# Paired-head attention: the spread of the two inverse row sums moves from TensorE's products to a GpSimd copy and one transpose

## The chip, the cores and the metric

The kernel runs on one core of a Trainium2 chip. The metric is the device time of one execution in microseconds, the median of several runs. Five engines work side by side on the core: PE (TensorE, matrix products), DVE (VectorE), ACT (ScalarE), POOL (GpSimd) and SP (SyncE, which here only issues DMAs). They meet at semaphores.

## The reference, cut to what matters

The program is two model blocks in a row. The change lies in the attention of the first block's second layer: 512 query rows, 768 keys, 16 query heads of 64 dimensions, 4 key and value heads.

```python
def attend(q_blk, k, v):
    s = jnp.einsum('bqkgd,bskd->bkgqs', q_blk, k, preferred_element_type=jnp.float32) * scale
    p = jax.nn.softmax(s, axis=-1).astype(v.dtype)
    return jnp.einsum('bkgqs,bskd->bqkgd', p, v)
...
out_lat = jnp.moveaxis(o, 0, 1).reshape(b, S, D_ATTN) @ out_w
```

The kernel does not divide the probabilities by their row sum. It multiplies the 64 outputs of a head by the inverse of the sum afterwards. The outputs stand there turned, with the dimensions on the partitions (head 0 on partitions 0 to 63, head 1 on 64 to 127) and the 128 query rows along the free axis, whereas the inverse sums stand with the query rows on the partitions, one number for each head. So every inverse has to be turned and repeated over 64 partitions.

## The kernel before, in words

`attend_pairs` (L3109) handles two heads and 128 query rows as one unit; there are 8 pairs of heads times 4 row tiles, so 32 units, numbered n = 0 to 31. Each engine has its own program, written out in order. A unit passes through these steps:

- PE `scores(n)` (L3179): 18 products of the halved queries and keys into three PSUM banks.
- DVE `maxima(n)`: the reduction over the scores (L3258), then a 128x2 multiplication by minus the scale (L3261).
- ACT `exponentials(n)`: two activations with their row sums (L3231).
- DVE `invert(n)`: the reciprocal of both row sums (L3266), which raises the semaphore `inverse`.
- PE `turn(n)`: twelve transposes of the probabilities (L3191), copied out of PSUM by ACT (L3238) and DVE (L3272). DVE copies two of the three banks when n is even and one when n is odd.
- PE `output(n)`: twelve products of the values and the turned probabilities (L3206), then the spread of the inverses: for each head one product of a broadcast 128x64 column and the identity (L3210). A float32 product shows as two records in the trace, so a unit has four records of L3210.
- DVE `scale_out(m)` for every second unit (L3279, L3281), ACT L3243 and DVE L3287 write the high and low parts of the result.

PE's order is scores(0), and then for every n: scores(n+1), turn(n), output(n-1). DVE's order is maxima(n+1), invert(n), the copies of turn n, and what leaves. `scores(n+2)` first waits for all copies of turn n, since it writes the same banks.

POOL's program in this stage has two parts. It splits the queries of pairs 1 to 7 (L3155, L3157) and the keys of three groups (L3152, L3154) into high and low parts, which PE needs from scores(4p) and scores(8g) on. Then `cut_ahead` (L3163, working at L151 and L134) splits the first four blocks of the next stage's weights, `attn_out_w`. It is the last thing that POOL does here.

The stage is one `Block`. At its end all five engines meet at a barrier; only then does the next stage begin (`project_add`, whose products have the line L728 and whose first row load is L1551).

Of the kernel before, what the change touches and what calls it, by code (L numbers as in the profile page):

```python
# [15 lines left out]
P = 128  # L16
# [3 lines left out]
NL, NC = LAT // P, CTX // P  # L20
# [7 lines left out]
HD = 64  # L28
# [3080 lines left out]
def attend_pairs(env, base, pairs, keys, scale, qT, q_parts, kT, k_parts):  # L3109
# [5 lines left out]
    ps = env.ps  # L3115
    kt = keys // P
    n_units = NL * len(pairs)
    with Stage(env, base) as st:
        prob = st.sb("probabilities", [P, 2, 2 * keys])
        pT = st.sb("probabilities_turned", [P, 2, 2 * keys])  # L3120
        whole = st.sb("outputs", [P, 2, 2 * P])
        stat = st.sb("row_stats", [P, 8, 4])
        middle, score, shift, exped = st.sem("shared_bank_half"), st.sem("scores"), st.sem("shifts_ready"), st.sem("exponentials")
        inverse, turned = st.sem("inverses_ready"), st.sem("banks_turned")
        pT_a, pT_v = st.sem("turned_copied_by_act"), st.sem("turned_copied_by_dve")
        outs, scaled, high, left = st.sem("outputs"), st.sem("outputs_scaled"), st.sem("outputs_high"), st.sem("outputs_left")
        queries, keys_ = st.sem("queries_halved"), st.sem("keys_halved")
        block = st.block()

        def spot(n, a, b):  # L3130

            return flat(ps[:, 3 * (n % 2):3 * (n % 2) + 3, :])[:, a:b]

        head = lambda r: slice(r * keys, (r + 1) * keys)
        one = lambda n, r, i: stat[:, 2 * (n % 4) + r, i:i + 1]
        by_act = lambda n: 1 + n % 2

        def copied(n):

            acts = sum(by_act(m) for m in range(n + 1))  # L3140
            return (pT_a, acts), (pT_v, 3 * (n + 1) - acts)

        @block.sync
        def _(sp):
            env.ring_.load_to(sp, len(env.ring_.ends) + SLOTS)

        @block.gpsimd
        def _(pool):
            for p in range(1, len(pairs)):
                if p % 2 == 0:  # L3150
                    g = p // 2
                    pool.tensor_copy(k_parts[0][:, g, :], kT[:, g, :])  # L3152
                    pool.drain()
                    pool.tensor_tensor(k_parts[1][:, g, :], kT[:, g, :], k_parts[0][:, g, :], ALU.subtract).then_inc(keys_, 1)  # L3154
                pool.tensor_copy(q_parts[0][:, p, :], qT[:, p, :])  # L3155
                pool.drain()
                pool.tensor_tensor(q_parts[1][:, p, :], qT[:, p, :], q_parts[0][:, p, :], ALU.subtract).then_inc(queries, 1)  # L3157
            env.ring_.cut_ahead(pool, [(slice(k, k + 2), slice(0, HALF)) for k in range(0, 8, 2)])

        @block.tensor  # L3160
        def _(pe):
            def scores(n):
                qs, ks = pairs[n // NL][0:2]  # L3163
                i = slice(n % NL * P, (n % NL + 1) * P)
                if n % NL == 0 and n:
                    pe.wait_ge(queries, n // NL)
                if n % (2 * NL) == 0 and n:
                    pe.wait_ge(keys_, n // (2 * NL))
                if n >= 2:
                    for sem, count in copied(n - 2):  # L3170
                        pe.wait_ge(sem, count)
                w = keys // 3
                for c in ((2, 2), (0, 1), (1, 0)):
                    for m, (x, y) in enumerate(((0, 0), (0, 1), (1, 0))):
                        for r in range(2):
                            a = c[r] * w
                            if (c[r], r, m) == (0, 1, 0):
                                pe.wait_ge(middle, n + 1)
                            mm = pe.matmul(spot(n, r * keys + a, r * keys + a + w), qs[r][x][:, i], ks[r][y][:, a:a + w],  # L3179
                                           start=m == 0, stop=m == 2, skip_group_check=True)  # L3180
                            if (c[r], r, m) == (2, 0, 2):
                                mm.then_inc(middle, 1)
                mm.then_inc(score, 1)

            def turn(n):
                for t in range(2 * kt):
                    if t == 0:
                        pe.wait_ge(exped, 2 * n + 1)
                    if t == 4:
                        pe.wait_ge(exped, 2 * n + 2)  # L3190
                    tr = pe.transpose(spot(n, t * P, (t + 1) * P), prob[:, n % 2, t * P:(t + 1) * P], env.ident[:])  # L3191
                    if t % 4 == 3:
                        tr.then_inc(turned, 1)

            def output(n):
                vs, m = pairs[n // NL][2], n // 2
                if n % 2 == 0 and m >= 2:
                    pe.wait_ge(scaled, m - 1)
                for sem, count in copied(n):
                    pe.wait_ge(sem, count)  # L3200
                a = n % 2 * P
                rows = [slice(r * HD, (r + 1) * HD) for r in range(2)]
                for t in range(kt):
                    for r in range(2):
                        b = r * keys + t * P
                        pe.matmul(ps[rows[r], 6 + m % 2, a:a + P], vs[t], pT[:, n % 2, b:b + P], start=t == 0, stop=t == kt - 1,  # L3206
                                  skip_group_check=True)
                pe.wait_ge(inverse, n + 1)
                for r in range(2):
                    mm = pe.matmul(ps[rows[r], 6 + m % 2, 2 * P + a:3 * P + a], one(n, r, 3).broadcast_to([P, HD]), env.ident[:],  # L3210
                                   start=True, stop=True, skip_group_check=True)
                if n % 2 == 1:
                    mm.then_inc(outs, 1)

            scores(0)
            for n in range(n_units):
                if n + 1 < n_units:
                    scores(n + 1)
                turn(n)
                if n >= 1:  # L3220
                    output(n - 1)
            output(n_units - 1)

        @block.scalar
# [872 lines left out]
def build(nc, ins, out):  # L4097
# [20 lines left out]
    with ExitStack() as es:  # L4118
# [117 lines left out]
        for p in range(QH // 2):  # L4236
            g = 2 * p // (QH // KVH)
            vs = [kv[:, t_, KVH * HD + g * HD:KVH * HD + (g + 1) * HD] for t_ in range(NT)]
            pairs.append(([tuple(x[b, p, :] for x in halved["q"]) for b in halves_],
                          [tuple(x[b, g, :] for x in halved["k"]) for b in halves_], vs, tuple(x[:, p, :] for x in oT)))  # L4240
        attend_pairs(env, AREA - 3 * SLOT + QH // 2 * LAT, pairs, TOK, HD ** -0.5, whole["q"], halved["q"], whole["k"], halved["k"])
        stream = expert_stream(env, 1)
        project_add(env, 2 * NL * D, X, oT, KD, gate=env.mod_dram[1, 0, 2 * D:3 * D], ahead=lambda sp: stream.load_to(sp, SLOTS + 2))
# [115 lines left out]
```

## Time and profile before

| what | value |
|---|---|
| median of 3 runs | 3410.76 us |
| lowest, highest run | 3409.8, 3413.1 us |
| span of the profiled execution | 3415.6 us |
| PE busy in the span | 3074.9 us, 90% |
| DVE, ACT, POOL busy in the span | 1344.1 us, 992.2 us, 848.0 us |
| this attention stage | 1660.3 to 1819.1 us in the profiled execution |

The median is the middle of the plain runs. The span is that of one further execution which the profiler recorded, 4.8 us above the median; the times in the trace are counted from its start. Idle time of an engine counts only where the work that ends a stage waits for it. The granted clock of TensorE is given as a share: 1.00 is 2.4 GHz and 0.50 is 1.2 GHz.

### The profile page before, as it was taken

What the parts mean: (1) busy time and instruction counts of PE and PEld (TensorE: products, weight loads), DVE (VectorE), ACT (ScalarE), POOL (GpSimd) and SP (SyncE); (2) the same over time, 40 slices, a digit from 0 to 9 for tenths busy, and PEclk for the clock granted to TensorE, in tenths of its full rate; (3) what the DMA queues carried; (4) which work ended last, traced back from release to release, by engine and by line L of the source; (5) the groups of instructions that cost most, each with busy time, mean ns of one, the idle gap of its engine ahead of it and who ended that gap; (6) DMA issues with size and microseconds to landing.
All of it is one profiled execution on the core that took longest, in us unless ns stands there. A gap on an engine that the chain in (4) does not pass through costs nothing. (4 is left out here: it accounts for less than half of the span.)

```text
span 3415.6 us, 41560 instructions
## 1 busy us (share of the span) xinstructions
PE 3074.9 (90%) x16557; PEld 1975.1 (58%) x16557; DVE 1344.1 (39%) x2157; ACT 992.2 (29%) x2252; POOL 848.0 (25%) x599
## 2 busy tenths in 40 slices
PE   5999997889969999979899698887998999889998
PEld 2778885667723333327687233332776646668877
DVE  1118876775321111115774221212626853433321
ACT  3112124664122121224463111111333331432211
POOL 4333333760000101022301000000432203334443
PEclk9999999999979999999999899999999999999999
DMA  5444454533199999973304999999123224132130
GB/s 216 160 165 136 154 188 155 167 105 141 45 385 401 394 403 384 403 286 138 112 2 178 356 402 410 404 412 363 56 90 108 71 105 148 50 130 99 68 138 36
DMA packets 272046, 697.22 MB, mean 204 GB/s; under 512 B 16017, under 2 KB 62957, under 8 KB 269549
## 3 DMA queue, kind: packets, MB, share of 16 engines
q1 hardware_dynamic: 263072, 672.32, 52.2%
q0 software_dynamic: 6656, 16.78, 2.0%
q10 hardware_dynamic: 2124, 5.46, 0.4%
q8 instruction: 132, 2.16, 0.3%
q14 instruction: 62, 0.50, 0.0%
HBM read 647.30 MB, written 47.22 MB: 203 GB/s over the span
## 5 line engine op out<-in xcount | busy, mean ns | idle before, releaser
L728 PE MATMUL ps<-h_parts,weights_high 128*128 128x512 f32 (+3 forms) x2560 | 743.7, 376 | 26.8 <-PEq L261 13.6
L134 POOL TENSOR_TENSOR weights_low<-ring,weights_high 128x1024 fp32r<-128x1024 f32 (+1 forms) x205 | 499.6, 2441 | 679.2 <-ACT weights_high L127 669.4
L728 PEld LDWEIGHTS ps<-h_parts,weights_high 128*128 128x128 f32 (+2 forms) x2560 | 465.0, 189 | 132.0 <-issue 26.9
L728 PE MATMUL ps<-h_parts,weights_low 128*128 128x512 f32 (+2 forms) x1280 | 478.2, 374 | 0.0
L2370 PE MATMUL ps<-area 128*32 128x512 f32 (+1 forms) x1632 | 286.3, 598 | 2.6 <-ACT area L2458 2.5
L728 PEld LDWEIGHTS ps<-h_parts,weights_low 128*128 128x128 f32 (+1 forms) x1280 | 241.9, 189 | 46.5 <-issue 0.6
L127 ACT ACTIVATE weights_high<-ring 128x1024 fp32r<-128x1024 f32 x137 | 142.8, 1053 | 250.2 <-PE ps L728 217.1
L2568 PE MATMUL ps<-area 128*64 128x512 f32 x832 | 190.0, 609 | 20.7 <-ACT area L2648 7.0
L728 PE MATMUL ps<-weights_high,h_parts 128*128 128x512 f32 x608 | 196.8, 399 | 0.0
L2370 PEld LDWEIGHTS ps<-area 128*32 128x32 f32 (+1 forms) x1632 | 84.1, 124 | 189.4 <-issue 186.6
L1192 DVE SCALAR_TENSOR_TENSOR area<-area,param_columns 128x772 f32<-128x772 f32 x128 | 182.2, 1424 | 10.3 <-issue 0.9
L2370 PE MATMUL ps<-ring,area 128*32 128x512 f32 (+1 forms) x864 | 155.4, 595 | 0.1
L2568 PEld LDWEIGHTS ps<-area 128*64 128x64 f32 x832 | 69.5, 140 | 132.6 <-issue 131.0
L2356 POOL DMA_INDIRECT summed_rows<-area,picked_half_rows x16 | 25.1, 1568 | 483.6 <-DVE area L2495 483.6
L728 PEld LDWEIGHTS ps<-weights_high,h_parts 128*128 128x128 f32 x608 | 115.1, 189 | 34.1 <-issue 7.5
L728 PE MATMUL ps<-weights_high,y_parts 128*128 128x512 f32 x384 | 126.7, 402 | 0.0
L2568 PE MATMUL ps<-ring,area 128*64 128x512 f32 x432 | 104.1, 629 | 20.0 <-DMA ring<-in_moe_w 6.8
L728 PE MATMUL ps<-weights_low,h_parts 128*128 128x512 f32 x304 | 120.4, 396 | 0.0
L2557 POOL DMA_INDIRECT area<-normed_rows,picked_rows x16 | 15.7, 981 | 396.8 <-PE ps L2574 367.1
L728 PE MATMUL ps<-weights_high,hidden_parts 128*128 128x512 f32 x352 | 111.7, 398 | 2.3 <-PEq L261 2.3
L128 POOL CAST weights_high<-ring 128x1024 fp32r<-128x1024 f32 (+1 forms) x49 | 50.7, 1035 | 252.5 <-PE ps L728 252.3
L1381 ACT ACTIVATE weight_parts<-ps,area 128x128 f32<-128x128 f32 x384 | 104.5, 387 | 29.2 <-PE ps L1307 29.0
(525 smaller groups left out, 4830.2 us busy)
## 6 DMA issues: line engine op xcount, KB each, us to landing
area<-in_moe_w SPq DMA_DIRECT2D x103, 2048.0 KB, 24.7
ring<-in_moe_w SPq DMA_DIRECT2D x54, 2048.0 KB, 26.0
weight_parts<-in_moe_w SPq DMA_DIRECT2D x35, 2048.0 KB, 24.8
ring<-in_ada_w SPq DMA_DIRECT2D x24, 2048.0 KB, 8.8
ring<-in_ssd_in_w SPq DMA_DIRECT2D x12, 2048.0 KB, 8.1
ring<-in_w_in SPq DMA_DIRECT2D x11, 2048.0 KB, 7.8
ring<-in_w_ffn_in SPq DMA_DIRECT2D x10, 2048.0 KB, 7.9
area<-x_dram SPq DMA_DIRECT2D x12, 1024.0 KB, 5.0
```

The source lines that it names most:

```text
L127: return eng.activation(hi, src, ACT.Copy)
L128: return eng.tensor_copy(hi, src)
L134: pool.tensor_tensor(lo, views[k][:, ks, cols], hi, ALU.subtract).then_inc(self.low_p, 1)
L728: mm = pe.matmul(out, a, b, start=start and n == 0, stop=stop and n == 2)
L1192: last = dve.scalar_tensor_tensor(c, pad[:, f % 2, j:j + width], col(env, "ssd_conv_w", j * 32 + f), c, ALU.mult, ALU.add)
L1381: last = act.activation(ex[:, u % 3, d, h * P:(h + 1) * P], spread_at(u, d)[:, h * P:(h + 1) * P], ACT.Exp, bias=nacum[:, c, hh:hh + 1])
L2356: pool.indirect_dma_start(out=halves, out_offset=at(env.spots, e), in_=y[e % 2], in_offset=None, compute_op=ALU.add).then_inc(added, 16)
L2370: mm = pe.matmul(ps[i * n:(i + 1) * n, bank, :], x, w, start=first, stop=last, skip_group_check=True)
L2557: pool.indirect_dma_start(out=rows_in[e % 2], out_offset=None, in_=env.xn_dram[layer], in_offset=where).then_inc(gathered[e % 2], 16)
L2568: mm = pe.matmul(ps[i * L:(i + 1) * L, bank, :], x, w, start=first, stop=last, skip_group_check=True)
```

## The change

A new tile `inverses_by_dim` holds, for each of four units in turn, 128 query rows by 128 columns. POOL gets a step `widen(n)`: it waits for the inverses of unit n and copies the two of them, each repeated 64 times along the free axis, into that tile. PE waits for this copy instead of the inverses themselves, and one transpose of the 128x128 tile writes what the two products wrote before. The widening stands in POOL's program in order: after the split of pair p come the four units of pair p-1, after the split of pair 7 the last eight units, and only then `cut_ahead`.

```diff
-        stat = st.sb("row_stats", [P, 8, 4])
+        stat, wide = st.sb("row_stats", [P, 8, 4]), st.sb("inverses_by_dim", [P, 4, P])
...
+            def widen(n):
+                pool.wait_ge(inverse, n + 1)
+                pool.tensor_copy(wide[:, n % 4, :].rearrange("p (r d) -> p r d", r=2),
+                                 stat[:, 2 * (n % 4):2 * (n % 4) + 2, 3:4].broadcast_to([P, 2, HD])).then_inc(widened, 1)
+
             for p in range(1, len(pairs)):
...
                 pool.tensor_tensor(q_parts[1][:, p, :], qT[:, p, :], q_parts[0][:, p, :], ALU.subtract).then_inc(queries, 1)
+                for n in range(NL):
+                    widen(NL * (p - 1) + n)
+            for n in range(n_units - NL, n_units):
+                widen(n)
             env.ring_.cut_ahead(pool, [(slice(k, k + 2), slice(0, HALF)) for k in range(0, 8, 2)])
...
-                pe.wait_ge(inverse, n + 1)
-                for r in range(2):
-                    mm = pe.matmul(ps[rows[r], 6 + m % 2, 2 * P + a:3 * P + a], one(n, r, 3).broadcast_to([P, HD]), env.ident[:],
-                                   start=True, stop=True, skip_group_check=True)
+                pe.wait_ge(widened, n + 1)
+                tr = pe.transpose(ps[:, 6 + m % 2, 2 * P + a:3 * P + a], wide[:, n % 4, :], env.ident[:])
                 if n % 2 == 1:
-                    mm.then_inc(outs, 1)
+                    tr.then_inc(outs, 1)
```

POOL's program at the end of the stage, before (`bank0_4` and the like are semaphores; L254 is the barrier at the stage's end):

```order
L3155 CAST q_high_12168<-area 128x512
L3157 TENSOR_TENSOR q_low_12169<-area,q_high_12168 128x512
L151 CAST weights_high<-ring 128x1024 [waits slot2_landed]
L134 TENSOR_TENSOR weights_low<-ring,weights_high 128x1024
L151 CAST weights_high<-ring 128x1024
L134 TENSOR_TENSOR weights_low<-ring,weights_high 128x1024
L151 CAST weights_high<-ring 128x1024
L134 TENSOR_TENSOR weights_low<-ring,weights_high 128x1024
L151 CAST weights_high<-ring 128x1024
L134 TENSOR_TENSOR weights_low<-ring,weights_high 128x1024
L261 UNCONDITIONAL_BRANCH
L254 UNCONDITIONAL_BRANCH [waits barrier_Pool_Activation_PE_DVE_SP_gather]
```

The same place with the change (L3151 is the widening; `bank0_4` is the semaphore of the inverses):

```order
L3160 CAST q_high_12168<-area 128x512
L3162 TENSOR_TENSOR q_low_12169<-area,q_high_12168 128x512
L3151 COPY area<-area 128x128 [waits bank0_4] x8
L151 CAST weights_high<-ring 128x1024 [waits slot2_landed]
L134 TENSOR_TENSOR weights_low<-ring,weights_high 128x1024
L151 CAST weights_high<-ring 128x1024
L134 TENSOR_TENSOR weights_low<-ring,weights_high 128x1024
L151 CAST weights_high<-ring 128x1024
L134 TENSOR_TENSOR weights_low<-ring,weights_high 128x1024
L151 CAST weights_high<-ring 128x1024
L134 TENSOR_TENSOR weights_low<-ring,weights_high 128x1024
L261 UNCONDITIONAL_BRANCH
```

All four weight blocks now stand behind the last of 32 waits for the inverses, and between them and the barrier there is nothing.

PE's program for one unit in the middle of the stage, before:

```order
L3191 MATMUL ps<-identity,area 128x128 x12
L3206 MATMUL ps<-area 64x128 x12
L3210 MATMUL ps<-identity,area 64x128 x2
L3179 MATMUL ps<-k_high_12170,q_high_12168 128x256 x2
L3179 MATMUL ps<-k_low_12171,q_high_12168 128x256 x2
```

And with the change:

```order
L3200 MATMUL ps<-identity,area 128x128 x12
L3215 MATMUL ps<-area 64x128 x12
L3218 MATMUL ps<-identity,area 128x128
L3188 MATMUL ps<-k_high_12170,q_high_12168 128x256 x2
L3188 MATMUL ps<-k_low_12171,q_high_12168 128x256 x2
```

The two products of 64 columns became one transpose of 128, at the same place between the outputs and the next scores.

## Rows read from the trace of the kernel before

**Rows 1.** Windows: length; busy PE, PEld, DVE, ACT, POOL; clock; DMA share, GB/s

```profile
1665.60:1675.80 10.20, 8.54 (x52) 7.45 (x54) 5.78 (x9) 6.04 (x14) 9.48 (x10) 0.52 0.00 0
1703.40:1812.00 108.60, 105.19 (x1377) 93.44 (x1375) 81.30 (x142) 69.03 (x142) 0.00 (x0) 1.00 0.01 2
...
2192.00:2198.00 6.00, 6.00 (x16) 1.99 (x18) 0.00 (x0) 0.00 (x0) 0.00 (x0) 0.53 1.03 422
2198.00:2204.00 6.00, 6.00 (x23) 2.15 (x20) 0.90 (x2) 0.00 (x0) 0.00 (x0) 1.00 1.03 422
```

**Rows 2.** Timeline of PE, units 15 to 17: start, length, instruction [idle before]

```profile
1740.11 1.53 PE L3191 MATMUL ps<-identity,area 128*128 128x128 f32 x12
...
1741.57 1.53 PE L3206 MATMUL ps<-area 128*64 128x128 f32 x24
...
1742.93 0.39 PE L3210 MATMUL ps<-identity,area 128*64 128x128 f32 x4
...
1743.25 0.39 PE L3179 MATMUL ps<-k_high,q_high 64*128 64x256 f32 x2
...
1744.51 1.53 PE L3191 MATMUL ps<-identity,area 128*128 128x128 f32 x12
...
1748.03 0.39 PE L3179 MATMUL ps<-k_high,q_high 64*128 64x256 f32 x2 [0.31 <-DVE area L3272]
...
1749.29 1.53 PE L3191 MATMUL ps<-identity,area 128*128 128x128 f32 x12
```

**Rows 3.** Timeline of DVE over the same units

```profile
1742.13 0.16 DVE L3266 RECIPROCAL area<-area 128x2 f32<-128x2 f32 x1
...
1744.62 1.76 DVE L3258 TENSOR_REDUCE area<-ps 128x2 f32<-128x1536 f32 x1 [1.42 <-PE ps L3179]
1746.46 0.17 DVE L3261 TENSOR_SCALAR area<-area 128x2 f32<-128x2 f32 x1
...
1746.61 1.27 DVE L3272 COPY area<-ps 128x512 f32<-128x512 f32 x2
```

**Rows 4.** Timeline of the stage's beginning, POOL, DVE and PE

```profile
1662.52 0.82 POOL L3152 CAST k_high<-area 128x768 fp32r<-128x768 f32 x1
1663.48 1.80 POOL L3154 TENSOR_TENSOR k_low<-area,k_high 128x768 fp32r<-128x768 f32 x1
1663.53 1.77 DVE L3261 TENSOR_SCALAR area<-area 128x2 f32<-128x2 f32 x1
...
1665.98 1.27 POOL L3157 TENSOR_TENSOR q_low<-area,q_high 128x512 fp32r<-128x512 f32 x1
...
1666.39 2.85 PE L3191 MATMUL ps<-identity,area 128*128 128x128 f32 x12 [3.67 <-ACT area L3231]
...
1703.40 1.53 PE L3191 MATMUL ps<-identity,area 128*128 128x128 f32 x12
```

**Rows 5.** L3261 alone, 1660 to 1700: count, shortest, median and longest ns

```profile
L3261 DVE TENSOR_SCALAR area<-area x7: 224/505/1774, 1663.5 to 1695.2; 128x2 f32<-128x2 f32 x7
```

**Rows 6.** Timeline of the four weight blocks on POOL, and one L3261 beside them

```profile
1682.51 1.05 POOL L151 CAST weights_high<-ring 128x1024 fp32r<-128x1024 f32 x1
...
1694.19 2.36 POOL L134 TENSOR_TENSOR weights_low<-ring,weights_high 128x1024 fp32r<-128x1024 f32 x1
1695.17 1.41 DVE L3261 TENSOR_SCALAR area<-area 128x2 f32<-128x2 f32 x1
```

**Rows 7.** Timeline of the stage's end and the next one's first instruction

```profile
1812.92 0.16 DVE L3266 RECIPROCAL area<-area 128x2 f32<-128x2 f32 x1
...
1816.79 0.39 PE L3210 MATMUL ps<-identity,area 128*64 128x128 f32 x4
...
1818.64 0.42 DVE L3287 TENSOR_TENSOR outputs_low<-area,outputs_high 128x256 fp32r<-128x256 f32 x1 [0.48 <-ACT outputs_high L3243]
1819.34 0.34 SPq L1551 DMA_DIRECT2D area<-mod_rows_dram  x1
```

**Rows 8.** POOL's groups by line and shape: busy us, mean ns of one

```profile
L350 POOL CAST identity_bf<-identity 128x128 bf16<-128x128 f32 x1 | 0.3, 290 | 0.1
```

More of the change, by code:

```diff
@@ L3126, in attend_pairs @@
         outs, scaled, high, left = st.sem("outputs"), st.sem("outputs_scaled"), st.sem("outputs_high"), st.sem("outputs_left")
-        queries, keys_ = st.sem("queries_halved"), st.sem("keys_halved")
+        queries, keys_, widened = st.sem("queries_halved"), st.sem("keys_halved"), st.sem("inverses_widened")
         block = st.block()
```

## The prediction

> **What bounds the kernel now.** I read the windows of the attention stage first. Over the 108.6 us from 1703.4 on PE is busy 105.2 us at full clock, DVE 81.3, ACT 69.0, POOL not at all, and the DMA engines rest [rows 1]. So the stage looks as if PE alone set its pace, and the change takes work from PE. The timeline corrects this [rows 2, 3]. The starts of the transposes L3191 lie 4.40 us apart after an odd unit (1740.11 to 1744.51) and 4.78 us after an even one (1744.51 to 1749.29). In the odd interval PE goes from L3210 straight to the next scores. In the even one it waits 0.31 us for DVE: scores end, DVE reduces (1744.62, 1.76 us), scales, inverts, copies two banks (1746.61 to 1747.88), and only then the scores start at 1748.03. That chain holds nothing of L3210. Work taken from PE counts in the odd intervals alone: 15 of them.
>
> Then I looked at the two ends. At the start PE idles 3.67 us before its first transpose at 1666.39 [rows 4]. At the end the last inverse starts at 1812.92, the last instruction of the stage ends at 1819.06 (1818.64 + 0.42), and the next stage's first instruction comes at 1819.34 [rows 7]: a barrier, 0.28 us behind the last engine. POOL's own work had ended at 1696.55, 122 us earlier [rows 6].
>
> **Four products become one transpose.** I count from the last output product to the next scores [rows 2]. The 24 records of L3206 start at 1741.57 and take 1.53 us, 0.27 us of it the last one's flight, so they start 0.055 us apart and the last at 1742.83. The scores start at 1743.25: 0.42 us. A transpose costs more than one of those records: twelve in 1.53 us are 0.11 us apart. And between kinds of another shape a step passes: from 1740.11 the twelfth transpose starts at 1741.37 and the next kind could follow at 1741.48, but does at 1741.57, 0.09 us later. The new transpose has 128 columns of weights, L3206 has 64, the scores have 64 rows, so it pays that step on both sides: 0.055 + 0.11 + 2 x 0.09 = 0.34 us instead of 0.42. I take 0.08 us per odd unit, 15 x 0.08 = 1.2 us gained. Bounds: one step only, 0.17 x 15 = 2.5 us gained; two steps of 0.2 us, 0.15 x 15 = 2.2 us lost.
>
> The Trainium skill, page "TensorEngine Tiling (Array Packing)", section "Key Properties", has a rule that speaks against this change: changing the tiling mode, not just the tile, drains TensorE. By that rule the unit gets one mode change more than before (128x64 to 128x128 to 64x128). The page gives no price. The trace agrees that something passes, 0.09 us at 1741.48; what this sequence costs no row shows, and rival F below carries it.
>
> **The widening itself.** The nearest row is POOL's only 128x128 copy, 0.29 us [rows 8]; the widening reads float32 with a repeated element, and I bound it by 0.29 and 0.61 us, POOL's 128x512 cast, four times as wide (0.61 is also what L3155 takes per instance; the 128x768 cast took 0.82 [rows 4]). I take 0.3. It is needed late: the inverse of unit 15 is there at 1742.13 + 0.16, and PE reaches the product that uses it only in the next round, about 1747.33, 5 us later. Where a split of keys and queries stands before a widening, POOL is away 4.73 us (1662.52 to 1667.25 [rows 4]), one interval is 4.4 to 4.8 us, and about 4 us of slack are left. So I cost the new wait of PE at nothing; behind it in PE's queue stand the next scores, which would be late with it.
>
> **What is moved on POOL: the start.** Before, POOL runs all seven splits back to back from 1660.5. DVE's tiny L3261, 0.17 us in the steady units [rows 3], took 1.77 us at 1663.53 and ended at 1665.30, when POOL's L3154 ended (1663.48 + 1.80 = 1665.28) [rows 4]. The same at 1695.17: 1.41 us, ended at 1696.58, POOL's L134 at 1696.55 [rows 6]. Among seven instances in 1660 to 1700 the median is 0.505 us [rows 5]. So L3261 waits for a running POOL instruction to its end. The Trainium skill says so too ("SBUF — State Buffer", "Who interferes with whom": a tensor_scalar in a two-port mode and a GpSimd instruction exclude each other); the trace agrees, 1.77 against 0.17 us.
>
> With the change POOL stops after the split of pair 1, at 1662.5, and waits for the first inverse. The first L3261 then takes 0.2 us: everything after it starts 1.6 us earlier. The seven intervals from turn 0 to turn 7 took 1703.40 - 1666.39 = 37.0 us [rows 4]; at the steady pace they are 4 x 4.78 + 3 x 4.40 = 32.3 us, and the first is about 0.5 us shorter since no output stands in it. The excess of 4.7 to 5.2 us is two things: other L3261 instances held by POOL (sum about 2.3 us), and PE at granted clock 0.52 from 1665.6 to 1675.8 [rows 1], after its idle 3.67 us. The idle shrinks to 2 us. If the clock stays at 2.4 GHz all of it comes back, 1.6 + 4.7 + 0.5 = 6.8 us. If it falls all the same (for less long), I take 2.7 us off: 4.1. An idle stretch of 2.2 us kept the clock here (PE's last product at 1816.79 ends near 1817.2 and it goes on at 1819.4 [rows 7]), which is why I take the first; it is close.
>
> **The splits in their new places.** After the widening of units 3, 11 and 19 POOL splits keys and queries. From the inverse at time 0: the widening ends near 0.6, the four instructions run to 0.6 + 4.73 = 5.3, the last, 1.27 us long, from 4.0. The L3261 after next comes 4.33 us after the inverse (1742.13 to 1746.46 [rows 3]), 4.25 with PE's gain, and would be held to 5.3: 1.05 us, in an interval that DVE bounds. Three times: 3.2 us lost. If the widening takes 0.25 us longer, L3261 slips in before the last instruction and nothing is lost. Bounds 0 and 3.2; I take 3.2, by the 0.29 us row. The query-only splits last 2 us and meet no L3261.
>
> **What is moved on POOL: the end.** `cut_ahead` stood at 1682.51 and ran to 1696.55, 14.04 us [rows 6], under 120 us of cover. Now it begins when the last inverse (1812.92 + 0.16) has been widened: about 1813.5. It ends at 1813.5 + 14.04 = 1827.6 in the old time scale, against 1819.06. The cover is gone but for 5.5 us, and the barrier waits: 8.5 us lost. PE, done at 1817.2, idles 10.6 us instead of 2.2. After its 3.67 us of idle at the start the clock fell to 0.52; it will fall here. When it came back from an idle stretch at 2192 it ran 6 us at 0.53 and then at 1.00 [rows 1]; at the stage's start it took from 1666.4 to 1675.8. The next stage starts with dense products, so I take 5.4 us at half clock. Where twelve transposes take 2.85 instead of 1.53 us [rows 2, 4], each such us loses 0.46 us: 2.4 us, bounds 1.5 and 4.3.
>
> **The sum**, against the profiled execution: -6.8 (start) + 3.2 (splits held against) - 1.2 (transposes) + 8.5 (barrier) + 2.4 (clock) = +6.1 us, 3415.6 to 3421.7. The span is 4.8 us above the median of the runs; nothing in the difference touches the stage, so I add 6.1 us to 3410.8: **3416.9 us**. The next stage's loads start behind the same barrier (1819.34), so nothing downstream absorbs the shift.
>
> **The rivals.**
>
> A, the forecast: barrier held by POOL, clock kept at the start: 3416.9.
>
> B, as A, but the clock falls at the start: + 2.7, 3419.6. For it: 2 us of idle follow an earlier gap. Against: the 2.2 us stretch that kept it.
>
> C, the forecast without the three holds: 3413.7. It decides on 0.2 us of phase between POOL's last instruction and L3261.
>
> D, the other side: the weight blocks delay nobody, since the barrier does not wait for POOL's last block or PE's first products need block one only. Then the stage ends by PE, and with the start's 6.8, the transposes' 1.2 and no holds: 3410.8 - 8.0 = 3402.8, faster. It decides on whether POOL stands in the barrier. Its program says that it does (the wait for the gathering barrier follows L134), and in the trace all engines start together behind the last; hence a small chance.
>
> E, PE waits for the widening: the copy would have to take 4 us, thirteen times the row of 0.29. At 5 us each, POOL would bound every interval, some 0.5 us x 32 = 16 us more: 3433.
>
> F, the changes of shape cost more than the products saved, +2.2 instead of -1.2 us: 3420.3.
>
> **How the numbers follow.** A 0.45, B 0.25, C 0.18, D 0.04, E 0.02, F 0.06. Within 0.2% (6.8 us; about what can be told from no change) means up to 3417.6. A lies just below it and its own spread (clock 1.5 to 4.3, start by half a us either way) puts a third of it above; B, E and F lie above but for a tenth; C below. Slower: 0.45/3 + 0.9 x 0.33 = 0.44; faster 0.04, from D; same 0.52. The range takes in A, B and C with most of their spreads: 3412.5 to 3421.5. Either way I expect a time above the one before.
>
> **What would show it.** POOL's L151 starting after the last inverse instead of behind the splits, and the next stage's first load 14.3 us behind it, with PE idle about 10 us: the end. L3261 of 0.2 us at the stage's start, the clock row of 1665 to 1676 at 1.00: the start. L3261 of about 1.2 us at units 5, 13 and 21 alone: the splits. Odd intervals of 4.32 us with the even ones at 4.78: the transposes. Wrong would be: PE waiting for POOL's copy within the stage, odd intervals above 4.40, or a barrier that opens before L134 has ended.

## The result, and the profile after

| what | before | with the change |
|---|---|---|
| median of 9 runs each | 3413.99 us | 3424.27 us |
| lowest, highest | 3409.35, 3418.30 us | 3419.90, 3427.36 us |
| ratio to before, 95% interval | | 1.0025 (1.0015 to 1.0035) |
| span of the profiled execution | 3415.6 us | 3422.5 us |

The kernel became slower by 0.25%, some 8.5 us by the ratio and 10.3 us by the medians. The prediction was wrong. It said 3416.9 us, 6.1 us above the median of that time, and rated no difference that can be measured likelier (0.52) than slower (0.44). The measured time also lies above its range, which ended at 3421.5. Both the difference and the base were too low: the three runs first shown had a median 3.2 us below that of nine. The rival that it names B, the clock falling at the start, is the branch that happened; its 8.8 us come near the measured difference, but with two other terms off in opposite ways, as shown below.

In the whole-kernel page nothing tells of it: PE has 3076.0 us of busy time instead of 3074.9. The waits of the attention stage do. The columns are who waited for whom, us in total, times, and the longest:

```profile
POOL area L3151 <- DVE area L3273: 119.5, 32, 6.8
...
PE ps L728 <- PEq L261: 10.6, 1, 10.6
```

POOL waits 32 times for the inverses, 119.5 us in all, which costs nothing by itself. PE waits 10.6 us at the barrier, where it waited about 2.2 before. The timeline shows the stage's end, as [rows 6] and [rows 7] did:

```profile
1811.10 0.16 DVE L3273 RECIPROCAL area<-area 128x2 f32<-128x2 f32 x1
...
1811.32 0.29 POOL L3151 COPY area<-area 128x128 f32<-128x128 f32 x1 [1.81 <-DVE area L3273]
1811.55 1.04 POOL L151 CAST weights_high<-ring 128x1024 fp32r<-128x1024 f32 x1
...
1815.25 0.33 PE L3218 MATMUL ps<-identity,area 128*128 128x128 f32 x1
...
1823.54 2.34 POOL L134 TENSOR_TENSOR weights_low<-ring,weights_high 128x1024 fp32r<-128x1024 f32 x1
1826.18 0.34 SPq L1551 DMA_DIRECT2D area<-mod_rows_dram  x1
```

From the last inverse to the next stage's first load pass 15.1 us (1811.10 to 1826.18); it was 6.4 us (1812.92 to 1819.34, [rows 7]). PE starts its last transpose at 1815.25, and POOL splits weights until 1825.88. The stage begins at almost the same moment in both executions (the activation table load at 1660.28 and 1660.30), so the two can be laid side by side. After this wait the clock is low. Windows of the wait and of the first products after it, with columns as in [rows 1]:

```profile
1815.60:1826.20 10.60, 0.00 (x0) 0.01 (x1) 2.86 (x3) 0.42 (x1) 9.84 (x6) 0.64 0.00 0
1826.20:1832.00 5.80, 5.78 (x14) 4.54 (x15) 0.00 (x0) 0.00 (x0) 0.00 (x0) 0.50 0.77 244
```

To compare kernels finer than whole runs allow, I use two lengths from each trace: the **attention stage**, from its table load (L3231 before) to the next stage's first load (L1551), and the **next stage**, from there to the router's load (L2087). Before they are 159.1 and 46.8 us, with the change 165.9 and 49.5. The sum is 9.5 us longer.

Of these 9.5 us the profiled span shows only 6.9. The stage behind, the experts, gave 5.3 back, and the rest of the program took 2.6 more: from L2087 to the next ring load (L184) 544.8 us passed in the execution before, 539.5 in the one after. The change touches nothing in it, and over all twelve traces of this text the same stretch takes 538.2 to 547.8 us. First before, then after:

```profile
1866.16 0.37 SPq L2087 DMA_DIRECT2D area<-in_moe_router_w  x1
...
2410.93 0.37 SPq L184 DMA_DIRECT2D ring<-in_w_in  x1
```

```profile
1875.72 0.37 SPq L2087 DMA_DIRECT2D area<-in_moe_router_w  x1
...
2415.22 0.37 SPq L184 DMA_DIRECT2D ring<-in_w_in  x1
```

So single executions scatter by several microseconds for reasons outside this stage, and whole-kernel ratios below carry an interval of about 0.1% to either side.

### The profile page after: what moved, and what is told of

It is laid out like the page before. It is cut to its first block and busy times, and to the rows that moved or that the text cites. A ratio compares the mean times of both kernels' runs of the same rounds, so it can differ in the third digit from the quotient of the medians.

```text
span 3422.5 us, 41400 instructions
## 1 busy us (share of the span) xinstructions
PE 3076.0 (90%) x16461; PEld 1972.6 (58%) x16461; DVE 1347.7 (39%) x2157; ACT 991.2 (29%) x2252; POOL 855.8 (25%) x631
## 5 line engine op out<-in xcount | busy, mean ns | idle before, releaser
L134 POOL TENSOR_TENSOR weights_low<-ring,weights_high 128x1024 fp32r<-128x1024 f32 (+1 forms) x205 | 499.0, 2438 | 561.5 <-ACT weights_high L127 551.6
L1192 DVE SCALAR_TENSOR_TENSOR area<-area,param_columns 128x772 f32<-128x772 f32 x128 | 182.3, 1424 | 10.3 <-issue 0.9
L2370 PE MATMUL ps<-ring,area 128*32 128x512 f32 (+1 forms) x864 | 155.4, 595 | 0.1
L2568 PE MATMUL ps<-ring,area 128*64 128x512 f32 x432 | 100.8, 612 | 15.1 <-DMA ring<-in_moe_w 5.3
```

The source lines that it names most:

```text
L134: pool.tensor_tensor(lo, views[k][:, ks, cols], hi, ALU.subtract).then_inc(self.low_p, 1)
L1192: last = dve.scalar_tensor_tensor(c, pad[:, f % 2, j:j + width], col(env, "ssd_conv_w", j * 32 + f), c, ALU.mult, ALU.add)
L2370: mm = pe.matmul(ps[i * n:(i + 1) * n, bank, :], x, w, start=first, stop=last, skip_group_check=True)
L2568: mm = pe.matmul(ps[i * L:(i + 1) * L, bank, :], x, w, start=first, stop=last, skip_group_check=True)
```

## The experiments

Theory P says that the loss comes from where POOL's work stands: four weight blocks behind the last inverse, the barrier, and the clock. Rival S says that the spread itself is slower, by its copy, its wait or its transpose.

**1. The weight blocks late, nothing else** (kernel before):

```diff
...
+            pool.wait_ge(inverse, n_units)
             env.ring_.cut_ahead(pool, [(slice(k, k + 2), slice(0, HALF)) for k in range(0, 8, 2)])
```

> The kernel before with one wait added: POOL waits for the inverses of unit 31 before it splits the four weight blocks. Splits of queries and keys, and the two products of the spread, stay as before. Theory P (the loss comes from POOL's blocks behind the last inverse): POOL ends near 1827 us of the span instead of 1696.6, the next stage's first load comes 8 us later than 1819.34, its first products run some 5.5 us at half clock (2.5 us lost), and about 2 us come back because the blocks no longer hold DVE's L3261 at 1683 to 1697; in sum 8 to 10 us slower than before, as much as the whole change. Theory S (the loss comes from the spread by copy and transpose): no difference from before but the 2 us gained.

Measured: ratio 1.0031 (1.0020 to 1.0041), median 3422.45 against 3413.40 us. The attention stage takes 165.6 us, the next one 48.2. The timeline of its end:

```profile
1806.47 1.04 POOL L151 CAST weights_high<-ring 128x1024 fp32r<-128x1024 f32 x1 [128.71 <-DVE area L3267]
...
1818.46 2.34 POOL L134 TENSOR_TENSOR weights_low<-ring,weights_high 128x1024 fp32r<-128x1024 f32 x1
1821.10 0.34 SPq L1551 DMA_DIRECT2D area<-mod_rows_dram  x1
1821.14 0.77 PE L728 MATMUL ps<-weights_high,outputs_high 128*128 128x512 f32 x1 [10.63 <-PEq L261]
```

One wait on POOL, with neither copy nor transpose, makes the kernel as slow as the whole change does. PE again stands 10.6 us at the barrier. S falls as the main cause.

**2. The changed kernel with the blocks between the units.** `block(m)` does one turn of `cut_ahead`'s loop:

```diff
...
                 for n in range(NL):
                     widen(NL * (p - 1) + n)
+                    if p == len(pairs) - 1:
+                        block(n)
             for n in range(n_units - NL, n_units):
                 widen(n)
-            env.ring_.cut_ahead(pool, [(slice(k, k + 2), slice(0, HALF)) for k in range(0, 8, 2)])
```

> The changed kernel with one thing moved: POOL splits one weight block after the widening of each of the units 24 to 27, instead of all four after unit 31. Copy, transposes and the order of the other splits stay as changed. Theory P: POOL is done before the last inverse, the stage ends by DVE at about 1817.5, 1.5 us earlier than in the kernel before, with PE idle only 2 us, so the clock stays; in sum 11 us faster than the changed kernel and 1 to 2 us faster than before. Theory S: it stays 7 to 10 us slower than before.

Measured: ratio 1.0003 (0.9994 to 1.0012). The stages take 157.6 and 48.4 us. POOL's last block and its last copy, then the end of the stage:

```profile
1796.03 2.37 POOL L134 TENSOR_TENSOR weights_low<-ring,weights_high 128x1024 fp32r<-128x1024 f32 x1
...
1810.37 0.30 POOL L3151 COPY area<-area 128x128 f32<-128x128 f32 x1 [1.80 <-DVE area L3285]
...
1816.08 0.43 DVE L3306 TENSOR_TENSOR outputs_low<-area,outputs_high 128x256 fp32r<-128x256 f32 x1 [0.48 <-ACT outputs_high L3262]
1816.78 0.34 SPq L1551 DMA_DIRECT2D area<-mod_rows_dram  x1
```

The stage ends by DVE again and is 8.3 us shorter than with the change. All of the loss is gone with copy, wait and transpose still there. One thing I had not expected: after only 2.2 us of PE idle the clock fell in the next stage for 3.4 us, and the stage took 48.4 instead of 46.8 us. The same idle left the clock alone in the kernel before. The window in kernel 2, then the one in the kernel before:

```profile
1817.60:1821.00 3.40, 3.40 (x10) 2.66 (x9) 0.00 (x0) 0.00 (x0) 0.00 (x0) 0.50 0.82 247
```

```profile
1817.00:1826.00 9.00, 6.80 (x33) 5.39 (x30) 1.27 (x3) 1.11 (x2) 0.00 (x0) 1.00 0.63 192
```

So the stage gained 1.5 us over the kernel before, and the clock took it back in this execution.

**3. The changed kernel's waits on POOL, the old products:**

```diff
                 pool.wait_ge(inverse, n + 1)
-                pool.tensor_copy(wide[:, n % 4, :].rearrange("p (r d) -> p r d", r=2),
-                                 stat[:, 2 * (n % 4):2 * (n % 4) + 2, 3:4].broadcast_to([P, 2, HD])).then_inc(widened, 1)
...
-                pe.wait_ge(widened, n + 1)
-                tr = pe.transpose(ps[:, 6 + m % 2, 2 * P + a:3 * P + a], wide[:, n % 4, :], env.ident[:])
+                pe.wait_ge(inverse, n + 1)
+                for r in range(2):
+                    mm = pe.matmul(ps[rows[r], 6 + m % 2, 2 * P + a:3 * P + a], one(n, r, 3).broadcast_to([P, HD]), env.ident[:],
+                                   start=True, stop=True, skip_group_check=True)
```

> The changed kernel with the two products per unit put back and the copy left out; POOL keeps all its 32 waits for the inverses at their places, so its splits and blocks stay where the change moved them. Theory P: 0.5 to 1 us faster than the changed kernel (the odd intervals 4.40 instead of 4.44 us), so 7 to 9 us slower than before. Theory S: back to the time before.

Measured: ratio 1.0022 (1.0013 to 1.0031), stages 165.0 and 48.6 us. The odd intervals (from the transposes of an odd unit to those of the next) are 4.39 to 4.41 us from unit 3 on. The stage is 0.9 us shorter than with the change, and the loss stays.

**4. The transpose alone** (kernel before; one constant tile for all units, so that this kernel leaves out the scaling by the inverse sums):

```diff
...
+            pool.memset(flat(wide[:]), 0.001).then_inc(widened, 1)
...
                 pe.wait_ge(inverse, n + 1)
-                for r in range(2):
-                    mm = pe.matmul(ps[rows[r], 6 + m % 2, 2 * P + a:3 * P + a], one(n, r, 3).broadcast_to([P, HD]), env.ident[:],
-                                   start=True, stop=True, skip_group_check=True)
+                if n == 0:
+                    pe.wait_ge(widened, 1)
+                tr = pe.transpose(ps[:, 6 + m % 2, 2 * P + a:3 * P + a], wide[:, n % 4, :], env.ident[:])
```

> The kernel before with one transpose of a constant 128x128 tile per unit in place of the two products; the tile is filled once, so the inverse sums do not enter the output and that scaling is left out. POOL's order stays as before. Theory P: odd intervals 4.44 us instead of 4.40, 0.6 us slower than before, not to be told from it. Theory S: 5 us or more slower. My forecast's own term, 1.2 us gained, would show as odd intervals of 4.32 us.

Measured: ratio 1.0002 (0.9993 to 1.0011), stages 158.5 and 48.3 us. The stage's length says nothing of the transpose here: filling the tile delays POOL's splits, so other instances of L3261 meet them (the first takes 0.27 us instead of 1.77). The undisturbed odd intervals are 4.43 to 4.47 us, 0.05 more than the 4.40 of [rows 2]. PE's timeline of an odd unit shows why:

```profile
1729.68 1.53 PE L3207 MATMUL ps<-area 128*64 128x128 f32 x24
1731.14 0.33 PE L3212 MATMUL ps<-identity,area 128*128 128x128 f32 x1
1731.40 0.39 PE L3180 MATMUL ps<-k_high,q_high 64*128 64x256 f32 x2
...
1732.66 1.53 PE L3192 MATMUL ps<-identity,area 128*128 128x128 f32 x12
```

From the first output product to the spread pass 1.46 us, where L3210 followed after 1.36 (1741.57 to 1742.93, [rows 2]). From the spread to the scores pass 0.26 us instead of 0.32. The shorter spread is worth 0.06 us, and the step from the outputs to it, now between two shapes, costs 0.10 more: 0.04 to 0.05 us lost per odd unit.

**5. PE kept busy up to the barrier** (changed kernel):

```diff
...
             output(n_units - 1)
+            for _ in range(90):
+                pe.transpose(ps[:, 0, 0:P], env.ident[:], env.ident[:])
```

> The changed kernel with 90 extra transposes of the identity at the end of PE's program of the attention stage, written to a bank that nobody reads any more; they fill about 9.9 of the 10.6 us in which PE waits for POOL at the barrier. If the half clock after that wait costs what the sum says, the next stage (first load to next first load) takes 46.8 us instead of 49.5, and the kernel is 2.5 us faster than the changed one, 6 to 7 us slower than before. If the long next stage has another cause, nothing changes or the extra transposes delay the barrier.

Measured: ratio 1.0024 (1.0014 to 1.0033), median 3421.13 against 3414.13 us. The stages take 166.2 and 46.8 us. The transposes, the next products, and the window on them:

```profile
1813.73 9.99 PE L3231 MATMUL ps<-identity 128*128 128x128 f32 x90
1824.63 0.47 PE L728 MATMUL ps<-weights_high,outputs_high 128*128 128x512 f32 x1 [0.91 <-PEq L261]
```

```profile
1824.60:1830.60 6.00, 5.97 (x26) 4.86 (x27) 0.00 (x0) 0.04 (x1) 0.00 (x0) 1.00 0.82 255
```

Granted clock 1.00 against 0.50: the next stage is back at its old length, 2.7 us shorter than with the change. The whole-kernel ratio moved only from 1.0025 to 1.0024, within its interval; the term stands on the stage's length and the clock, not on the ratio.

**6. POOL's pieces paced, the old products.** POOL waits for the inverses of every unit, and does one piece after some of them:

```diff
...
+            then = {}
+            for p in range(2, len(pairs)):
+                then[NL * (p - 1)] = lambda p=p: queries_split(p)
+            for g in range(1, len(pairs) // 2):
+                then[2 * NL * g - 5] = lambda g=g: keys_split(g)
+            for m in range(4):
+                then[n_units - 7 + m] = lambda m=m: block(m)
+            queries_split(1)
+            for n in range(n_units):
+                pool.wait_ge(inverse, n + 1)
+                if n in then:
+                    then[n]()
```

> The kernel before with its two products, and POOL's order alone changed: after the split of pair 1 each further piece waits for the inverses of one unit: keys after units 3, 11, 19, queries after 4, 8, 12, 16, 20, 24, one weight block each after 25 to 28. If L3261's waits come from POOL instructions that run when it starts, no L3261 is held at all, the start gains as in the changed kernel, and the stage takes 154.8 us instead of 159.1 (table load to the next stage's first load); the kernel is 3 to 4 us faster than before. If the three waits in the changed kernel have another cause, they stay and it is 1.5 us faster.

Measured: the stages take 154.2 and 48.4 us; ratio 0.9999 (0.9989 to 1.0008), medians 3411.99 against 3414.13 us. All 32 instances of the small multiplication (L3261 before) by shortest, median and longest ns, to be compared with [rows 5]:

```profile
L3284 DVE TENSOR_SCALAR area<-area x32: 169/169/170, 1660.8 to 1803.2; 128x2 f32<-128x2 f32 x32
```

No instance is held, that is, none takes longer than its own 0.17 us beside a POOL instruction. The cause of the holds is settled: only the moments of POOL's instructions were changed. The stage is 4.8 us shorter than before, the next one 1.6 us longer, since the clock fell at the barrier as in kernel 2. A kernel faster by 3 us, as expected, is inside the interval, which reaches 3.8 us, but so is no difference.

**7. As 6, and PE busy while it waits at the start:**

```diff
...
+                if n == 1:
+                    for _ in range(8):
+                        pe.transpose(ps[:, 7, 0:P], env.ident[:], env.ident[:])
                 if n + 1 < n_units:
                     scores(n + 1)
+                if n == 0:
+                    for _ in range(15):
+                        pe.transpose(ps[:, 7, 0:P], env.ident[:], env.ident[:])
                 turn(n)
```

> As the paced kernel with products, and PE fills its first idle stretches with transposes of the identity into an unused bank: 15 ahead of turn 0 and 8 ahead of scores 2. If it is the idle stretch that lets the clock fall at the stage's start, the granted clock stays at 1.00 there and the stage takes 152 us; the kernel is 6 us faster than before. If not, the extra transposes cost up to 1 us.

Measured: ratio 0.9982 (0.9973 to 0.9991), medians 3406.03 against 3414.13 us; stages 152.1 and 46.8 us. The window that stood at 0.52 in [rows 1]:

```profile
1665.60:1675.80 10.20, 9.89 (x133) 8.75 (x130) 6.57 (x12) 5.85 (x12) 0.00 (x0) 1.00 0.01 2
```

The interval from turn 0 to turn 1 fell to 4.28 us; it was 5.94 or 5.95 before, with the change and in kernels 1 to 6. This kernel computes all that the one before does and is faster.

**8. As 6, with copy and transpose:** `widen(n)` in place of `pool.wait_ge(inverse, n + 1)`.

> The changed kernel with POOL's order paced as above, the copy ahead of each piece and the transpose kept. By the odd intervals of 4.44 us instead of 4.40 it is 0.6 to 0.7 us slower than the paced kernel with products, so about 3 us faster than before; no L3261 is held unless the copy's 0.3 us shift a block into one (a block ends 3.8 us after the copy, L3261 comes 4.3 us after the inverse).

Measured: ratio 0.9998 (0.9989 to 1.0007), stages 155.4 and 46.8 us, no instance held (168 to 171 ns), odd intervals 4.43 to 4.46 us. Stage against stage it is 1.2 us longer than kernel 6. 15 intervals by 0.05 are 0.75 of that, 0.2 is interval 1 (5.07 against 4.88 us), where the clock rose later, and 0.2 is the stretch from the last inverse to the next stage's first load (6.62 against 6.42 us), in which two spreads stand. Whole kernels do not tell them apart.

**9. The busy start alone** (kernel before, 30 transposes ahead of turn 0 since its idle time is longer, 8 ahead of scores 2; edit as in 7).

> The kernel before, POOL's order unchanged, with 30 transposes of the identity ahead of turn 0 and 8 ahead of scores 2 on PE, written to an unused bank. The first L3261 is still held 1.77 us, so turn 0 comes no earlier; if the fall of the clock was the larger part of the slow start, the granted clock stays at 1.00 and the stage takes about 3 us less than 159.1 us. If the holds alone made it slow, it takes 159 us.

Measured: ratio 1.0000 (0.9992 to 1.0009). At the start the clock did as expected, the time did not:

```profile
1657.50:1661.50 4.00, 4.00 (x46) 3.86 (x44) 3.87 (x3) 0.29 (x1) 3.86 (x4) 1.00 0.00 0
1661.50:1670.50 9.00, 8.35 (x97) 7.20 (x97) 5.57 (x9) 6.75 (x15) 8.29 (x9) 1.00 0.01 2
```

The stage still takes 159.1 us. PE runs at full clock and reaches turn 2 at 8.67 us after turn 0 instead of 11.79, and then meets POOL's splits and blocks in other places:

```profile
1690.26 2.35 POOL L134 TENSOR_TENSOR weights_low<-ring,weights_high 128x1024 fp32r<-128x1024 f32 x1
1690.29 2.35 DVE L3267 TENSOR_SCALAR area<-area 128x2 f32<-128x2 f32 x1
```

Six instances are held and take 1.79, 0.23, 1.66, 0.33, 1.67 and 2.35 us, where before the long ones were 1.77, 0.51, 0.85, 0.48 and 1.41. The holds also bring new idle time to PE: behind the hold at unit 5 it waits for DVE's copies from 1684.79 to 1687.06, 2.27 us, and then the clock falls after all, from 1688.3 on:

```profile
1688.30:1691.60 3.30, 3.30 (x20) 2.93 (x20) 3.07 (x2) 1.19 (x2) 3.16 (x3) 0.50 0.02 5
```

By turn 7 the 3.1 us gained at turn 2 are gone. My expectation took the two causes for independent terms. They are not: here the holds, and the fall of the clock behind one of them, took back what the busy start gave. Kernel 7 gains because it removes both.

**10. As 7, and 15 transposes before the barrier:**

> The paced kernel with products and the busy start, with 15 further transposes of the identity at the end of PE's program of the stage. In it the idle of 2.2 us at the barrier shrinks to some 0.6 us, so the next stage never runs at half clock: 46.8 us in every execution, where it took 48.3 us in four of the kernels so far. On average up to 1 us faster than the paced kernel with the busy start alone, 6 to 7 us faster than before.

Measured: ratio 0.9984 (0.9976 to 0.9993), stages 152.1 and 46.8 us. The forecast gain of up to 1 us over kernel 7 cannot be seen. Whether the 15 transposes keep the clock in every execution stays open: kernel 7 kept it in its profiled execution without them.

## Why the prediction was wrong, point by point

**The end of the stage: right.** The step said that POOL starts the blocks at 1813.5 and that the barrier opens 8.5 us later than it would. Measured from the last inverse it is 8.7 us (15.1 instead of 6.4). The four blocks took 14.3 us, not 14.04: two casts took 1.24 us instead of 1.04, each beside DVE's two-input subtraction into outputs_low. Kernel 1 shows that the late blocks alone are enough for a loss of this size (ratio 1.0031 against 1.0025), and kernel 2 that without them it is gone.

**The clock after the wait: right.** 2.4 us were forecast (5.4 x 0.46 is rather 2.5); the clock stayed low for 6.0 us of products, the next stage grew by 2.7, and kernel 5 took exactly these away.

**The start: the mechanism right, the branch wrong.** L3261 was not held at 1663.55 and turn 0 came 1.6 us earlier, as worked out:

```profile
1663.55 0.17 DVE L3268 TENSOR_SCALAR area<-area 128x2 f32<-128x2 f32 x1
...
1664.80 2.85 PE L3200 MATMUL ps<-identity,area 128*128 128x128 f32 x12 [2.06 <-ACT area L3238]
```

The forecast then took the clock to stay at 2.4 GHz, because an idle stretch of 2.2 us had kept it at the stage's end. It fell to 1.2 GHz at 1665, for seven microseconds instead of ten:

```profile
1665.00:1671.80 6.80, 5.92 (x35) 5.07 (x35) 3.05 (x6) 2.99 (x7) 0.29 (x1) 0.50 0.00 0
```

This is the first step that failed: 6.8 us were booked as gained. Turn 7 came 3.8 us earlier, and with the one hold of 0.7 and the longer odd intervals added back the start gave 4.6 us, near the 4.1 of rival B. The size of 6.8 was right for the branch that did not come: in kernel 7, where the clock stayed, turn 7 came 6.8 us earlier after the table load than before (36.3 instead of 43.1 us). The price of the fall was put too high in rival B: 2.1 us (the stages of kernels 6 and 7) instead of 2.7. The holds within the seven intervals sum to 2.7 us over their 0.17 each, not to the forecast's 2.3, on which no term of the sum hangs.

The evidence for the branch was thin. At the barrier the idle of 2.2 us was followed by a fall in kernels 2, 4 and 6, and by none in the kernel before and in 7, 8 and 9: the one row with the clock kept was one draw of several. And it came from another place. At the start the clock fell, for 6.8 us, in all seven traces in which PE idles 2.1 or 2.2 us there (with the change and in kernels 2, 3, 4, 5, 6 and 8). There PE had idled twice already just before, for 1.7 us up to 1655.46 and for 1.4 us up to 1660.34, and at the barrier it had not; whether that is the reason no run shows.

**The splits in their new places: right in kind, too large.** Exactly the three instances forecast were held, at units 5, 13 and 21. POOL's last split and DVE:

```profile
1761.64 1.27 POOL L3162 TENSOR_TENSOR q_low<-area,q_high 128x512 fp32r<-128x512 f32 x1
...
1762.06 0.88 DVE L3268 TENSOR_SCALAR area<-area 128x2 f32<-128x2 f32 x1
```

Each took 0.88 us instead of 0.17, 0.7 instead of the forecast 1.05, since POOL ended 0.1 us ahead of my count, L3261 came 0.1 later, and 0.17 us of its length are its own: 2.1 us instead of 3.2.

**The transpose: the sign wrong, the second step that failed.** 15 x 0.08 = 1.2 us gained were forecast; it was 15 x 0.05 = 0.7 us lost. The failed term is the step between shapes, 0.09 us, which I read off one place and used on both sides. From the last output record (23 x 0.055 us after the first) to the scores I counted 0.34 us against 0.42; kernel 4 has 0.20 + 0.26 = 0.46. The step into the transpose took 0.05 us more than taken, the one out of it 0.06 more. The rule of the Trainium skill that a change of tiling mode drains TensorE ("TensorEngine Tiling (Array Packing)", "Key Properties") agrees with this: 1.46 us from the outputs to the spread against 1.36. The transpose also loads 128 columns of weights where the product loaded 64, and no run separates the two. Rival F had the right sign; what was lost is a third of its 2.2 us.

**The widening: right.** 32 copies of 0.29 us, and PE never waited for one:

```profile
L3151 POOL COPY area<-area x32: 289/293/294, 1665.9 to 1811.3; 128x128 f32<-128x128 f32 x32
```

**The sum with the measured terms**: -4.6 (start) + 2.1 (holds) + 0.7 (transposes) + 8.7 (barrier) + 2.7 (clock) = +9.6 us, against the 9.5 that the two stages grew by. The forecast said +6.1. Of the 3.5 us between the two, 2.2 are the start, 1.9 the transposes, 0.2 the barrier and 0.3 the clock behind it, and the holds take 1.1 off. That rival B's sum comes out so near is luck in part, since its holds and its transposes are wrong in opposite ways. The base failed as well. I added my difference to the median of three runs, 3410.8; nine runs gave 3414.0. Added to the first, the 9.6 us give 3420.4, inside the range; added to the second 3423.6, outside. The range was cut for the terms alone and left no room for the scatter of the runs.

**Rivals.** D fell: the barrier waits for POOL. E fell: no wait for the copy. C fell: the holds are there.

## What to carry to other kernels

Work that an engine does in order behind a new wait moves with that wait: look at what stands last in its program before the barrier, and interleave it in pieces that fit between two waits. One row in which the clock survived a short idle stretch does not say that it will the next time, nor at another place, so give both branches their price and their chance. When one engine can hold another's small instruction, freeing time elsewhere can move it into the hold (kernel 9); remove the overlap first, then the idle time.

## What the runs showed of the hardware

- With the clock at half, the products of 128x512 start 0.43 us apart, at full clock 0.23. In the changed kernel the clock stayed low for 6.0 us after the products began behind 10.6 us of idle, in kernel 1, behind the same idle, for 3.0.
- After 2.2 us of PE idle at this barrier the clock fell in three traces of seven, for 3.4 us each time.
- Transposes of 128x128 in the idle time kept the clock at 1.00: 90 of them before the barrier (kernel 5), 15 and 8 at the stage's start (kernel 7).
- A DVE multiplication of 128x2 elements took up to 2.35 us, the whole length of a POOL subtraction of 128x1024, and ended with it; it takes 0.17 alone.
- A DVE subtraction with both inputs in SBUF is held too: the one into outputs_low took 2.59 us beside POOL's L134 instead of 0.41.

```profile
1812.74 2.34 POOL L134 TENSOR_TENSOR weights_low<-ring,weights_high 128x1024 fp32r<-128x1024 f32 x1
1812.78 2.59 DVE L3294 TENSOR_TENSOR outputs_low<-area,outputs_high 128x256 fp32r<-128x256 f32 x1
```
